# Bounding how many row gathers of the last head pair are in flight (one Trainium2 chip, 8 cores)

## The chip, the cores and the metric

The kernel runs one decoder layer on the 8 cores of one Trainium2 chip. Each core computes 32 of the 256 tokens by itself, reads the same weights from HBM as the others, and exchanges nothing with them. The metric is the device time of the slowest core in microseconds (us), as the median of several executions. The trace is of one profiled execution; its times count from the start of the core's span. The clock of TensorE (PE in the profile) is given as the granted share of its full 2.4 GHz, so 0.50 is the level of 1.2 GHz.

## The reference, cut to what matters

The layer has a token mixer (sparse attention and latent attention), a cross-attention, and a retrieval feed-forward (PEER). Only the end of the last one is touched here. For each token, each of 8 heads picks 16 of 16384 experts, and

```python
def chunk(args):
    x_c, e_c, g_c = args
    act = jax.nn.gelu(jnp.einsum('chkd,cd->chk', expert_u[e_c], x_c))
    return jnp.einsum('chk,chkd->cd', g_c * act, expert_v[e_c])
```

so that per token 128 rows of the table u (2048 floats, 8 KB each) are read and multiplied with the token's vector, and 128 rows of the table v are read and summed with the resulting weights. A residual, a layer norm and the store of the output follow.

## The kernel before, in words

All large inputs pass through a ring of 1 MB slots in SBUF. The first 185 places of the stream are weights; SyncE issues them in order, each when its slot is free. The last 64 places are gathers, issued by GpSimd (POOL in the profile) with one indirect DMA each (L1311): a gather fetches one row of 8 KB for each of the 128 partitions, 1 MB in all. The list GATHERED sets their order: for each of 4 pairs of heads, 8 gathers of table u and then 8 of table v. Below, u0 to u7 and v0 to v7 are the gathers of the last pair, unless another pair is named.

What each engine does with them:

- GpSimd issues the gathers in that order. Before the first u of a pair it waits until the experts of that pair are chosen, and before every gather for its slot (wait_slot_free): a slot that held rows of u is free when VectorE has multiplied them (semaphore dotted), one that held rows of v or weights when TensorE has used them (semaphore used). Nothing else holds a gather back, so up to 16 are outstanding.
- VectorE (DVE) waits for each gather of u and forms its dot products in one instruction (L1261), eight of them a pair. After the eighth, ScalarE computes the gelu (L971) and VectorE the weights and a block-diagonal matrix of them (L1264, L1269).
- TensorE waits for that matrix and then for each gather of v, and adds the rows up in a PSUM bank with 4 matmuls a gather, which the trace counts as 8 (L836).
- After the last gather's matmuls, VectorE, TensorE and ScalarE compute the layer norm (L1275 to L1287, L844, L973), and SyncE stores the result (L446).

The landing of a gather is counted on a semaphore of its slot, 16 for each gather (one from each of the core's 16 DMA engines). The function gather_landed waits until the count of the slot has reached the one that this gather brings; VectorE and TensorE call it before they read rows.

Of the kernel before, what the change touches and what calls it, by code (L numbers as in the profile page):

```python
# [43 lines left out]
PAIRS = PEER_HEADS // 2  # L44
# [54 lines left out]
WEIGHT_UNITS = len(STREAM)  # L99
# [24 lines left out]

GATHERED = [(pair, table, j) for pair in range(PAIRS) for table in "uv" for j in range(GATHERS)]
GATHER_UNIT = {g: WEIGHT_UNITS + n for n, g in enumerate(GATHERED)}

# [77 lines left out]
def layer_kernel(nc, a, out):  # L207
    ctx = ExitStack()
    with ctx:
# [164 lines left out]
        def wait_taken(eng, b, stage):  # L374

            eng.wait_ge(taken[b], use(b, stage) + 1)
# [14 lines left out]
        def dots_before(unit):  # L391

            return sum(g[1] == "u" for g in GATHERED[:unit - WEIGHT_UNITS + 1])

        def place(unit):

            return slots[SLOT[unit]]

        def wait_slot_free(eng, unit):

            last = FREE_AFTER[unit]
            if last < 0:
                return
            by_dve = 0 if last < WEIGHT_UNITS else dots_before(last)
            if last >= WEIGHT_UNITS and GATHERED[last - WEIGHT_UNITS][1] == "u":
                eng.wait_ge(dotted, by_dve)
            else:
                eng.wait_ge(used, last + 1 - by_dve)

        def gather_landed(eng, gather):  # L410

            unit = GATHER_UNIT[gather]
            before = SLOT[WEIGHT_UNITS:unit].count(SLOT[unit])
            eng.wait_ge(rows_in[SLOT[unit]], 16 * (before + 1))
            return place(unit)
# [14 lines left out]
        @block.sync  # L430
        def _(sp):

            sp.dma_start(x_all[:, :, :], a["x_all"]).then_inc(x_in, 16)
            sp.dma_start(x_own[:, :, :], a["x_own"]).then_inc(own_in, 16)
            for u in range(WEIGHT_UNITS):
                if u == MEM_FROM:

                    sp.wait_ge(used, max(n for n in range(u) if SLOT[n] in SLOT_MEM) + 1)
                    sp.dma_start(mem_t[:, :, :], a["mem_t"]).then_inc(mem_in, 16)
                wait_slot_free(sp, u)  # L440
                sp.dma_start(place(u), a["stream"][u, :, :]).then_inc(unit_in[SLOT[u]], 16)
                if u == 0:
                    for dst, src in const_loads:
                        sp.dma_start(dst, src).then_inc(const_in, 16)
            sp.wait_ge(normed, 1)
            sp.dma_start(out, res3[:, :]).then_inc(stored, 16)  # L446
            sp.wait_ge(stored, 16)
# [528 lines left out]
        def _(dve):  # L976
# [222 lines left out]
            def sixteen(lists):  # L1199

                for v, _, s in lists:
                    ins = dve.max(v[:, 0:8], s)
                chain.link(ins)
                for v, at, s in lists:
                    ins = dve.max_index(at[:, 0:8], v[:, 0:8], s)
                chain.link(ins)
                for v, _, s in lists:
                    ins = dve.match_replace(s, v[:, 0:8], s, -3e38)
                chain.link(ins)
                for v, _, s in lists:  # L1210
                    ins = dve.max(v[:, 8:16], s)
                chain.link(ins)
                for v, at, s in lists:
                    ins = dve.max_index(at[:, 8:16], v[:, 8:16], s)
                chain.link(ins)
# [73 lines left out]
        @block.gpsimd  # L1289
        def _(pool):  # L1290
            pool.memset(flat[:, :, :, :], 0.0).then_inc(cleared, 1)
            pool.memset(ones[:, :], 1.0).then_inc(cleared, 1)

            wait_taken(pool, "att0", "bias")
            pool.dma_start(bias_rows, bias_row[:, :]).then_inc(bias_out, 16)
            pool.wait_ge(bias_out, 16)
            for h in range(GRP):
                window = bass.AP(bias_rows.tensor, h * ROW, [[1, TOK], [GRP * ROW, STEPS], [1, T]])
                pool.dma_start(bias[h * TOK:(h + 1) * TOK, :, :], window).then_inc(bias_in, 16)

            pool.wait_ge(rope_ready, 1)
            wait_taken(pool, "att1", "kpet")
            for dst, src in late_loads:
                pool.dma_start(dst, src).then_inc(late_in, 16)
            for gather in GATHERED:
                pair, table, j = gather
                unit = GATHER_UNIT[gather]
                if table == "u" and j == 0:
                    pool.wait_ge(chosen, 2 * (pair + 1))
                wait_slot_free(pool, unit)  # L1310
                pool.indirect_dma_start(place(unit), None, a["peer_" + table],  # L1311
                                        bass.IndirectOffsetOnAxis(ap=experts[:, pair, j:j + 1], axis=0)
                                        ).then_inc(rows_in[SLOT[unit]], 16)
# [85 lines left out]
```

## Time and profile before

| what | us |
|---|---|
| median of 3 executions | 811.29 (810.49 to 812.55) |
| the profiled execution | 809.87 |
| its span on the slowest core (core 7) | 807.5 |
| fastest core (core 1) | 805.5 |
| busy: TensorE | 538.3 (67%) |
| busy: VectorE | 201.4 (25%) |
| busy: GpSimd | 97.3 (12%) |
| moved by DMA | 267.65 MB, mean 331 GB/s |

The profile's page has busy shares, the span in 40 equal slices (20.2 us each) with the busy share of the DMA engines and the rate in GB/s, the shares of the DMA queues, and the chain of work that ended last. The queries of the trace give instructions in order of time, with the idle time ahead of each and what ended it, and the busy times and the DMA rate of any stretch.

### The profile page before, as it was taken

How to read it: one execution, taken by the hardware profiler on the slowest of the kernel's cores; microseconds unless marked ns; L12 is line 12 of the kernel's file. 1: busy time of each engine (PE TensorE's matmuls, PEld its weight loads, DVE VectorE, ACT ScalarE, POOL GpSimd, SP SyncE). 2: the span in 40 equal slices, each digit the busy share in tenths (PEclk: the TensorE clock that was granted, in tenths of full speed). 3: DMA queues.
4: the chain of work that ended last, by engine and by line, in shares of the span. 5: the costliest groups of instructions: out<-in, count | busy, mean ns of one | idle time of the engine just before them, and what ended most of it. 6: DMA issues, size and time to landing. Idle time of an engine off the chain costs nothing.

```text
span 807.5 us, 7416 instructions; the slowest of 8 cores (805.5 to 807.5 us)
## 1 busy us (share of the span) xinstructions
PE 538.3 (67%) x3160; PEld 237.3 (29%) x3160; DVE 201.4 (25%) x471; ACT 57.0 (7%) x138; POOL 97.3 (12%) x80
## 2 busy tenths in 40 slices
PE   2999999789787775779878566695835042405134
PEld 2866753333342221247322101132422010000000
DVE  0101000220231110100100100145547954170531
ACT  0000000210321010000000000011202000000000
POOL 1000000001000000000000000000041687283000
PEclk9999999899997966779959555598867575555555
DMA  8999999999999999999999999999999999999993
GB/s 267 340 332 321 341 344 345 331 338 339 346 343 330 340 342 344 328 345 344 341 336 337 342 343 347 334 340 341 342 334 330 342 344 342 329 343 338 341 334 118
DMA packets 38160, 267.65 MB, mean 331 GB/s; under 512 B 4950, under 2 KB 5435, under 8 KB 6000
## 3 DMA queue, kind: packets, MB, share of 16 engines
q1 hardware_dynamic: 27936, 199.16, 72.6%
q0 software_dynamic: 9616, 67.85, 24.8%
q8 instruction: 25, 0.41, 0.2%
q10 hardware_dynamic: 576, 0.18, 0.1%
q14 instruction: 7, 0.06, 0.0%
HBM read 266.88 MB, written 0.28 MB: 331 GB/s over the span
## 4 chain that ended last, share of the span: by engine, by line
DMA 57%; PE 33%; DVE 6%; ACT 1%; issue 1%; SPq 0%; POOL 0%; POOLq 0%; DVEq 0%; ACTq 0%
DMA t_ring<-stream 33%; DMA t_ring<-peer_v,t_experts 16%; PE big L534 10%; PE big L547 9%; DMA t_ring_x<-stream 8%; PE acc L499 6%; PE big L836 2%; PE big L672 2%; DVE t_ring L1261 1%; PE acc L521 1%; PE fold L488 1%; DVE t_ring_x L1261 1%; DVE t_partial L993 0%; PE big L595 0%; DVE t_row_sums L1051 0%
## 5 line engine op out<-in xcount | busy, mean ns | idle before, releaser
L836 PE MATMUL big<-t_ring,t_diag 128*32 128x512 f32 x160 | 33.9, 948 | 114.1 <-DVE t_diag L1269 100.0
L1311 POOL DMA_INDIRECT t_ring<-peer_u,t_experts x20 | 31.6, 1578 | 424.4 <-PE acc L499 398.4
L499 PE MATMUL acc<-t_ring,t_x_own 128*32 128x512 f32 x432 | 64.4, 685 | 19.8 <-DMA t_ring<-stream 19.6
L993 DVE STREAM_TRANSPOSE t_partial<-acc 128x512 f32<-128x512 f32 (+1 forms) x37 | 25.9, 700 | 199.0 <-PE acc L499 178.4
L1261 DVE CUSTOM_DVE_ANT_0 t_ring<-t_ring,t_x_rep 128x2048 f32<-128x2048 f32 x20 | 45.7, 2292 | 64.2 <-DMA t_ring<-peer_u,t_experts 58.4
L534 PE MATMUL big<-t_x_all,t_ring 128*128 128x256 f32 x224 | 52.6, 395 | 0.0
L534 PEld LDWEIGHTS big<-t_x_all,t_ring 128*128 128x128 f32 x224 | 43.7, 198 | 9.8 <-issue 3.7
L836 PEld LDWEIGHTS big<-t_ring,t_diag 128*32 128x32 f32 x160 | 4.3, 132 | 141.5 <-DVE t_diag L1269 78.6
L547 PE MATMUL big<-t_ring,t_x_all 128*128 128x512 f32 x96 | 42.8, 599 | 0.0
L499 PE MATMUL acc<-t_ring,t_y_sum 128*32 128x512 f32 x88 | 20.4, 1018 | 11.9 <-DMA t_ring<-stream 11.0
L499 PE MATMUL acc<-t_ring,t_o_mla 128*32 128x512 f32 x104 | 19.7, 855 | 12.1 <-DMA t_ring<-stream 12.1
L1311 POOL DMA_INDIRECT t_ring<-peer_v,t_experts x20 | 23.1, 1154 | 35.7 <-PE big L836 20.8
L547 PEld LDWEIGHTS big<-t_ring,t_x_all 128*128 128x128 f32 x96 | 17.7, 190 | 25.1 <-issue 25.1
L672 PE MATMUL big<-t_ring,t_x_all 128*128 128x64 f32 x64 | 13.9, 422 | 16.0 <-DMA t_ring<-stream 16.0
L534 PE MATMUL big<-t_mem_t,t_ring 128*128 128x256 f32 x96 | 23.8, 410 | 1.0 <-DMA t_ring<-stream 1.0
L499 PEld LDWEIGHTS acc<-t_ring,t_x_own 128*32 128x32 f32 x432 | 10.4, 114 | 41.5 <-issue 28.6
L488 PE MATMUL fold<-t_partial,t_fold_m 128*32 128x128 f32 (+1 forms) x296 | 18.9, 331 | 4.0 <-DVE t_partial L993 4.0
L534 PEld LDWEIGHTS big<-t_mem_t,t_ring 128*128 128x128 f32 x96 | 19.6, 207 | 5.9 <-issue 3.0
L488 PEld LDWEIGHTS fold<-t_partial,t_fold_m 128*32 128x32 f32 x296 | 10.0, 132 | 37.2 <-issue 23.5
L499 PE MATMUL acc<-t_ring,t_x_t 128*32 128x512 f32 x112 | 16.4, 707 | 6.4 <-DMA t_ring<-stream 4.4
L499 PE MATMUL acc<-t_ring,t_o_nsa 128*32 128x512 f32 x104 | 16.4, 738 | 4.5 <-DMA t_ring<-stream 4.5
L1261 DVE CUSTOM_DVE_ANT_0 t_ring_x<-t_ring_x,t_x_rep 128x2048 f32<-128x2048 f32 x8 | 18.3, 2292 | 4.1 <-DMA t_ring_x<-peer_u,t_experts 4.0
(295 smaller groups left out, 595.2 us busy)
## 6 DMA issues: line engine op xcount, KB each, us to landing
t_ring<-stream SPq DMA_DIRECT2D x139, 1024.0 KB, 32.7
t_ring_x<-stream SPq DMA_DIRECT2D x18, 1024.0 KB, 32.9
t_ring_mem<-stream SPq DMA_DIRECT2D x14, 1024.0 KB, 32.3
t_ring_mid<-stream SPq DMA_DIRECT2D x4, 1024.0 KB, 30.0
t_ring_flat<-stream SPq DMA_DIRECT2D x4, 1024.0 KB, 32.2
t_ring_own<-stream SPq DMA_DIRECT2D x4, 1024.0 KB
t_x_all<-x_all SPq DMA_DIRECT2D x1, 2048.0 KB, 11.2
t_mem_t<-mem_t SPq DMA_DIRECT2D x1, 2048.0 KB, 31.6
```

The source lines that it names most:

```text
L488: mm = pe.matmul(dst[i * TOK:(i + 1) * TOK, 0:blocks * TOK], fold_m[:, :], turned[:, :, i, :], start=True, stop=True)
L499: mm = pe.matmul(acc[lit(name) % 2][j * TOK:(j + 1) * TOK, :], tokens[:, GRP * m + j, :], w[:, j * 512:(j + 1) * 512], start=m == 0, stop= ...
L521: mm = pe.matmul(acc[lit(name) % 2][j * TOK:(j + 1) * TOK, 0:CMP_HID], flat[:, kv, pos, :], w[:, i * CMP_HID:(i + 1) * CMP_HID], start=pos ...
L534: mm = pe.matmul(big[b // 2][:, b % 2 * T:(b % 2 + 1) * T], w[:, j * 512 + b * P:j * 512 + (b + 1) * P], x[:, k, :], start=k == 0 and b % ...
L547: mm = pe.matmul(big[t][:, :], x[:, k, t * P:(t + 1) * P], w[:, j * 512:(j + 1) * 512], start=k == 0, stop=k == KD - 1)
L672: mm = pe.matmul(big[0][:, t * ROPE:(t + 1) * ROPE], x_all[:, k, t * P:(t + 1) * P], w[:, k * P:k * P + ROPE], start=k == 0, stop=k == KD - 1)
L836: mm = pe.matmul(big[1][q * TOK:(q + 1) * TOK, :], diag[:, pair % 2, j, :], rows[:, q * 512:(q + 1) * 512], start=pair + j == 0, stop=pair ...
L993: dve.transpose(partial[:, n % 2, 0:cols], acc[n % 2][:, 0:cols]).then_inc(acc_taken[n % 2], 1)
L1261: dve.tensor_tensor_reduce(rows, rows, x2_rep[:, :], 1.0, 0.0, ALU.mult, ALU.add, dots[:, pair, j:j + 1]).then_inc(dotted, 1)
L1311: pool.indirect_dma_start(place(unit), None, a["peer_" + table], bass.IndirectOffsetOnAxis(ap=experts[:, pair, j:j + 1], axis=0)).then_inc ...
```

## The change

Before each gather of the last pair, GpSimd now waits, besides for the slot, for the landing of an earlier gather, found by a distance in the list of gathers: 5 for u0 to u3, 4 for u4 to u7, 3 for v0 to v3 and 2 for v4 to v7.

```diff
@@ -124,6 +124,7 @@
 GATHERED = [(pair, table, j) for pair in range(PAIRS) for table in "uv" for j in range(GATHERS)]
 GATHER_UNIT = {g: WEIGHT_UNITS + n for n, g in enumerate(GATHERED)}
+IN_FLIGHT = {"u": [5, 5, 5, 5, 4, 4, 4, 4], "v": [3, 3, 3, 3, 2, 2, 2, 2]}
@@ -1308,6 +1309,8 @@
                 if table == "u" and j == 0:
                     pool.wait_ge(chosen, 2 * (pair + 1))
                 wait_slot_free(pool, unit)
+                if pair == PAIRS - 1:
+                    gather_landed(pool, GATHERED[unit - WEIGHT_UNITS - IN_FLIGHT[table][j]])
                 pool.indirect_dma_start(place(unit), None, a["peer_" + table],
                                         bass.IndirectOffsetOnAxis(ap=experts[:, pair, j:j + 1], axis=0)
                                         ).then_inc(rows_in[SLOT[unit]], 16)
```

Written out, with "2:v3" for the gather v3 of the third pair (index 2):

| gather | u0 u1 u2 u3 | u4 u5 u6 u7 | v0 v1 v2 v3 | v4 v5 v6 v7 |
|---|---|---|---|---|
| waits for the landing of | 2:v3 2:v4 2:v5 2:v6 | u0 u1 u2 u3 | u5 u6 u7 v0 | v2 v3 v4 v5 |

## Rows read from the trace of the kernel before

**Rows 1.** Page, the span in 40 slices: TensorE clock, DMA share, rate.

```profile
PEclk9999999899997966779959555598867575555555
DMA  8999999999999999999999999999999999999993
GB/s 267 340 332 321 341 344 345 331 338 339 346 343 330 340 342 344 328 345 344 341 336 337 342 343 347 334 340 341 342 334 330 342 344 342 329 343 338 341 334 118
```

**Rows 2.** Chain that ended last, core 7, its end: start us, us, what.

```profile
751.67 46.32 DMA t_ring<-peer_v,t_experts
797.99 0.04 issue
798.04 1.98 PE big L836 x8
...
804.32 0.75 DVE t_res L1287
```

**Rows 3.** Busy time by stretch, core 7; last columns: TensorE clock, DMA share, GB/s.

```profile
760.00:786.00 26.00, 5.74 (x24) 0.61 (x24) 13.77 (x14) 1.49 (x2) 0.00 (x0) 0.50 1.00 337
...
788.00:790.00 2.00, 0.14 (x4) 0.00 (x0) 0.00 (x0) 0.00 (x0) 0.00 (x0) 1.00 0.92 307
790.00:792.00 2.00, 1.25 (x8) 0.16 (x8) 0.00 (x0) 0.00 (x0) 0.00 (x0) 0.77 0.79 274
792.00:794.00 2.00, 0.86 (x5) 0.20 (x8) 0.00 (x0) 0.00 (x0) 0.00 (x0) 0.50 0.50 209
794.00:796.00 2.00, 1.49 (x12) 0.20 (x8) 0.00 (x0) 0.00 (x0) 0.00 (x0) 0.50 0.35 147
796.00:798.00 2.00, 1.52 (x8) 0.00 (x0) 0.00 (x0) 0.00 (x0) 0.00 (x0) 0.50 0.11 45
```

**Rows 4.** Timeline of TensorE, core 7: 2:v3, 2:v6, v1, v3 and v7.

```profile
737.28 1.93 PE L836 MATMUL big<-t_ring_own,t_diag 128*32 128x512 f32 x8 [1.28 <-DMA t_ring_own<-peer_v,t_experts]
...
746.75 1.93 PE L836 MATMUL big<-t_ring,t_diag 128*32 128x512 f32 x8 [1.17 <-DMA t_ring<-peer_v,t_experts]
749.44 1.93 PE L836 MATMUL big<-t_ring,t_diag 128*32 128x512 f32 x8 [0.75 <-DMA t_ring<-peer_v,t_experts]
...
780.75 1.93 PE L836 MATMUL big<-t_ring_mem,t_diag 128*32 128x512 f32 x8 [1.46 <-DMA t_ring_mem<-peer_v,t_experts]
...
786.57 1.57 PE L836 MATMUL big<-t_ring_own,t_diag 128*32 128x512 f32 x8 [0.50 <-DMA t_ring_own<-peer_v,t_experts]
...
798.04 1.93 PE L836 MATMUL big<-t_ring,t_diag 128*32 128x512 f32 x8 [0.52 <-DMA t_ring<-peer_v,t_experts]
```

**Rows 5.** Timeline of GpSimd, core 7: issues of u0, u1, v6, v7.

```profile
706.79 2.71 POOL L1311 DMA_INDIRECT t_ring<-peer_u,t_experts  x1 [3.42 <-DVE t_dots L1261]
709.77 3.01 POOL L1311 DMA_INDIRECT t_ring_heads<-peer_u,t_experts  x1 [0.27 <-issue]
...
748.99 0.94 POOL L1311 DMA_INDIRECT t_ring<-peer_v,t_experts  x1 [2.17 <-PE big L836]
751.67 0.94 POOL L1311 DMA_INDIRECT t_ring<-peer_v,t_experts  x1 [1.75 <-PE big L836]
```

**Rows 6.** Timeline of VectorE, core 7: dots 2:u1, 2:u2, then u0, u7.

```profile
706.39 2.29 DVE L1261 CUSTOM_DVE_ANT_0 t_ring_heads<-t_ring_heads,t_x_rep 128x2048 f32<-128x2048 f32 x1 [0.38 <-DMA t_ring_heads<-peer_u,t_experts]
709.67 2.29 DVE L1261 CUSTOM_DVE_ANT_0 t_ring<-t_ring,t_x_rep 128x2048 f32<-128x2048 f32 x1 [0.97 <-DMA t_ring<-peer_u,t_experts]
...
752.74 2.29 DVE L1261 CUSTOM_DVE_ANT_0 t_ring<-t_ring,t_x_rep 128x2048 f32<-128x2048 f32 x1 [23.61 <-DMA t_ring<-peer_u,t_experts]
...
774.10 2.29 DVE L1261 CUSTOM_DVE_ANT_0 t_ring<-t_ring,t_x_rep 128x2048 f32<-128x2048 f32 x1 [0.42 <-DMA t_ring<-peer_u,t_experts]
```

**Rows 7.** First gather of all: its issue (timeline of GpSimd, core 7).

```profile
583.63 1.02 POOL L1311 DMA_INDIRECT t_ring<-peer_u,t_experts  x1 [397.84 <-PE acc L499]
```

**Rows 8.** DMA queues in 583.6 to 587.8, 587.8 to 588.3, 587.8 to 590.8: packets, MB, share.

```profile
q1 hardware_dynamic: 187, 1.36, 98.2%
...
q0 software_dynamic: 3, 0.02, 30.5%
...
q0 software_dynamic: 54, 0.44, 44.4%
```

**Rows 9.** Span and mean TensorE clock of three cores.

```profile
core 0: 807.4 us, clock 0.766
core 1: 805.5 us, clock 0.767
...
core 7: 807.5 us, clock 0.764
```

## Prediction, made before the changed kernel was run

> **What bounds the kernel now.** I read the page's 40 slices first: the DMA engines are nine tenths busy or more in every slice from the second to the last but one, at 320 to 347 GB/s, while TensorE in the last stage stands at 0.5 of its clock and waits [rows 1]. Then the end of the chain of waits: the last gather, v7, is issued at 751.67, lands 46.3 us later, and from the start of its matmuls at 798.04 to the end of the span at 807.5 nothing waits for DMA any more [rows 2]. In the timeline of TensorE every gather from v1 on starts its matmuls when it lands, and 1.93 us of matmuls fit into the gap to the next [rows 4]. So in the last 60 us the landing of v7 sets the end, and the 9.5 us behind it (matmuls, layer norm, store) don't depend on this change. The question is only when v7 lands.
>
> Next, how it lands, by the stretches of 2 us [rows 3]. In 760 to 786 all 16 DMA engines work, at 337 GB/s. From 788 on the share falls, 0.92, 0.79, 0.50, 0.35, 0.11, and is gone at 798. A gather gives each engine 8 of its 128 rows, so all have the same to do, yet some are done long before others. The shares sum to (0.92 + 0.79 + 0.50 + 0.35 + 0.11) x 2 = 5.3 us: the mean engine is done at 793.3, the last one **4.7 us** behind it. That is what could be won if all ended together, and it is what a bound on the gathers in flight acts on: an engine that is ahead finds its queue empty and stands still, and the others may use the rate that it leaves.
>
> Two rates follow. With all engines at work a gather takes 1.05 MB / 337 GB/s = 3.1 us. In 794 to 796 a share of 0.35 moves 147 GB/s, or 26.3 GB/s for an engine at work against 21.1 before; a row of 8 KB then takes 0.31 us, and 8 of them 2.5 us. So engines do get faster when others stand still, up to 1.25 times.
>
> **Part 1: the waits bind, and what is queued behind them.** u0 was issued at 706.79 [rows 5]; now it waits for 2:v3, whose matmuls start at 737.28 [rows 4]. The later issues move by a similar amount: v7 goes from 751.67 to the landing of v5. Behind the waiting instruction on GpSimd there are only the other gathers, and SyncE has nothing left but the store. No instruction is added on another engine; a passed wait costs GpSimd nothing that can be told in the rows.
>
> **Part 2: the step from one landing to a gather's own.** A bound of W in flight costs nothing as long as the time from the landing waited for to the gather's own is under W x 3.1 us. I build it from rows. From the semaphore to the start of the issue about 0.3 us: the matmuls that began at 749.44 end at 751.37, and v7's issue starts at 751.67 [rows 4, 5]. From the start of an issue to its first packet 4.2 us: the first gather of all is issued at 583.63, no packet of its queue is moved up to 587.8, and the first three come in the next half microsecond [rows 7, 8]. The 16 engines don't start at once (54 packets of the queue in 3 us, between those of the other queue): 0 to 1.2 us more, and I take 0.6, as the other queue is empty in the end. Then 2.5 us of rows at the fast rate, 3.1 at the slow. Sum 0.3 + 4.2 + 0.6 + 2.5 = **7.6 us**, with bounds of 7.0 and 8.8. For W = 5 and 4 (15.5 and 12.4 us) that is no loss, for W = 3 (9.3) neither, for W = 2 (6.2 us) it is one: 1.4 us for each step, and v4 to v7 are two such steps one behind the other.
>
> **Part 3: issues beside the dot products.** u0's issue took 2.71 us and u1's 3.01, v7's 0.94 [rows 5]. The long ones run beside dot products: those begin at 706.39 and 709.67, take 2.29 us [rows 6], and the issues end 0.8 us behind them, at 709.50 and 712.78. So an issue can't complete while a dot product runs. In the changed kernel u4 to u7, v0, v1 and v2 are released by landings of u, which release VectorE's dot product at the same moment. Such an issue ends 2.3 + 0.8 = 3.1 us behind the landing, not 0.3 + 0.94, and its step is 3.1 + (4.2 - 0.94) + 0.6 + 2.6 = **9.6 us**, bounds 9.0 and 10.4. With W = 4 it is hidden, with W = 3 it is just over 9.3.
>
> **Part 4: the engines drawn together.** With a bound W the engine ahead can't be further ahead than W x 3.1 less the step. At W = 5 that is about 8 us, at W = 4 with dot products 12.4 - 9.6 = 2.8. So by u7 the last engine should be 1.4 us behind the mean, and I add 0.6 for what isn't made up yet: 2.0 in place of 4.7. Between full recovery (1.0) and none (4.7) I take 2.0 because the fast rate of 26.3 GB/s leaves the late engines enough room to make up 2.7 us in the 25 us of the u gathers.
>
> **The sum.** u7 landed at 774.10 [rows 6]; now 774.1 - 4.7 + 2.0 = 771.4. v2 waits for it: 781.0. v4 waits for v2: 788.6. v6 waits for v4: 796.2. v7 is one gather behind v6, 2.5 to 3.1 us, 2.8: **799.0**, against 798.04 before, so +1.0 us. (The other chain, u5, v0, v3, v5, v7, ends at 797.6.) In words: 3.6 us are won up to v3 and about as much, and one more, is given back by two steps of 7.6 us and one of 9.6. Against the profiled execution 809.87 + 1.0 = 810.9; it was 1.4 below the median, so the median goes to 811.3 + 1.0 = **812.3**. With the lower bounds of every term, 774.1 - 4.7 + 1.0 + 9.0 + 7.0 + 7.0 + 2.5 = 795.9, it is -2.1; with the upper ones and no recovery, 774.1 + 10.4 + 8.8 + 8.8 + 3.1 = 805.2, it is +7.2. The other cores end within 2.0 us of core 7 [rows 9] and go the same way.
>
> **The rivals.** *Slower, at 815.0.* The late engines are late through something of their own and gain nothing when others stand still. Then u7 still lands at 774.1, and the same steps give 774.1 + 9.6 + 7.6 + 7.6 + 2.8 = 801.7, +3.7 us. Its place is the stretch u4 to v7; it decides if the last engine is still over about 4 us behind the mean at u7. For it: the share of 1.00 with 337 GB/s says that the engines are busy, not that they are held up by one another. Against it: the faster rows of 794 to 796, which could however come from other cores ending at the same time.
>
> *Faster, at 807.6.* The step at W = 2 is under 6.2 us, because the first packet comes sooner when few others are on the way; 4.2 us was seen only with the other queue full. Then nothing is given back, and v7 lands about 1 us behind the mean of 793.3, at 794.3: -3.7 us. The row of the first gather speaks against it: no packet at all for 4.2 us.
>
> A rule of the Trainium skill bears on this. The page DMA: Bandwidth & Descriptors, section Anatomy of one DMA, fits a transfer issued by GpSimd with 2.0 us and its bytes over 436 GB/s, and its section Latency and other measured facts says that the fixed part is smaller the lighter HBM is loaded. As an estimate from that page, 1 MB would take 4.4 us, two in flight would be enough to keep the engines at work, and the result would be the faster rival's. The trace's 4.2 us ahead of the first packet doesn't agree with it, at full load; no row shows it at light load.
>
> *No effect, at 811.3.* The waits pass at once. Only if landings came far earlier than the matmuls at 737.28 suggest, which the idle time ahead of them (1.28 us, ended by the DMA) excludes nearly.
>
> **Chances.** Forecast 0.50 (its own range 809.2 to 814.0), slower 0.28, faster 0.20, no effect 0.02. What a measurement of this kernel can tell from no change is about 0.3%, 2.4 us, so the bounds are 808.9 and 813.7. The forecast gives 0.44 within them, 0.05 above and 0.01 below; the slower rival 0.25 above and 0.03 within; the faster one 0.19 below and 0.01 within. Together faster 0.20, within 0.50, slower 0.30. The range leaves out half of the faster rival and the upper third of the slower one: 807.6 to 816.3.
>
> **What the changed profile would show.** GpSimd's issue of u0 at about 737, those of u4 to v2 each about 3 us long, those of v3 to v7 0.94. The dot products of the last pair a little earlier, u7 near 771. The gaps of TensorE between v3 and v7 uneven, pairs of landings close together with 7 to 8 us from each landing to the next but one. The DMA share below 0.9 from about 775 on, and its fall at the end within 3 us in place of 10. The forecast is wrong if the landings of v3 to v7 come every 3 us or less (the step is shorter: faster), or if u7 stays at 774 (nothing is recovered: slower), or if the share is already low in the stretch of u0 to u3, which would mean that even 5 in flight are too few.

## The result, and the profile after

The changed kernel takes 815.47 us (median of 7 runs, 813.65 to 828.56) where the kernel before takes 812.36 (7 runs); the ratio is 1.004, with a 95% interval of 1.003 to 1.005. So it is **slower by about 3.2 us**. The forecast was 812.3, +1.0 us. In some executions, whatever the kernel, the cores of one die (cores 0 to 3 or 4 to 7) show a lower granted clock and take some us longer; the ratios leave out the strongest of these, and below a mean "on undisturbed dies" counts only the dies whose four cores all show a clock above 0.75.

The spans of three cores, and the end of the chain that ended last (start us, us, what), of the changed kernel:

```profile
core 1: 807.0 us, clock 0.772
core 2: 811.7 us, clock 0.771
...
core 7: 807.5 us, clock 0.768
```

```profile
777.66 9.81 DMA t_ring_own<-peer_v,t_experts
787.48 0.02 issue
787.52 0.72 issue
788.24 7.85 DMA t_ring<-peer_v,t_experts
796.09 0.02 issue
796.13 0.50 issue
796.63 0.22 POOLq L210
796.85 5.34 DMA t_ring<-peer_v,t_experts
802.20 0.04 issue
802.24 1.98 PE big L837 x8
```

Where the chain of before had one transfer of 46.3 us that was issued long ahead [rows 2], this one has issue, landing, issue, landing: v3, v5, v7, each 0.7 us behind the landing that it waits for. GpSimd's own instructions on the same core (u0, u4, v2, v4 to v7):

```profile
738.90 0.94 POOL L1314 DMA_INDIRECT t_ring<-peer_u,t_experts  x1 [35.02 <-DMA t_ring_own<-peer_v,t_experts]
...
754.54 2.48 POOL L1314 DMA_INDIRECT t_ring_x<-peer_u,t_experts  x1 [5.51 <-DMA t_ring<-peer_u,t_experts]
...
774.15 2.17 POOL L1314 DMA_INDIRECT t_ring_mem<-peer_v,t_experts  x1 [0.30 <-issue]
...
785.78 0.94 POOL L1314 DMA_INDIRECT t_ring<-peer_v,t_experts  x1 [7.19 <-DMA t_ring_mem<-peer_v,t_experts]
788.24 0.94 POOL L1314 DMA_INDIRECT t_ring<-peer_v,t_experts  x1 [1.52 <-DMA t_ring_own<-peer_v,t_experts]
793.16 0.94 POOL L1314 DMA_INDIRECT t_ring<-peer_v,t_experts  x1 [3.98 <-DMA t_ring<-peer_v,t_experts]
796.85 0.94 POOL L1314 DMA_INDIRECT t_ring<-peer_v,t_experts  x1 [2.76 <-DMA t_ring<-peer_v,t_experts]
```

u0 is issued at 738.9 on this core where it was 706.8 on core 7 before, and v7 at 796.9 where it was 751.7 [rows 5]: the waits do bind. TensorE's matmuls of v2 to v7, which start when the gather lands:

```profile
785.07 1.94 PE L837 MATMUL big<-t_ring_mem,t_diag 128*32 128x512 f32 x8 [2.87 <-DMA t_ring_mem<-peer_v,t_experts]
787.52 1.62 PE L837 MATMUL big<-t_ring_own,t_diag 128*32 128x512 f32 x8 [0.52 <-DMA t_ring_own<-peer_v,t_experts]
792.44 1.94 PE L837 MATMUL big<-t_ring,t_diag 128*32 128x512 f32 x8 [3.30 <-DMA t_ring<-peer_v,t_experts]
796.13 1.94 PE L837 MATMUL big<-t_ring,t_diag 128*32 128x512 f32 x8 [1.76 <-DMA t_ring<-peer_v,t_experts]
799.79 1.93 PE L837 MATMUL big<-t_ring,t_diag 128*32 128x512 f32 x8 [1.73 <-DMA t_ring<-peer_v,t_experts]
802.24 1.93 PE L837 MATMUL big<-t_ring,t_diag 128*32 128x512 f32 x8 [0.51 <-DMA t_ring<-peer_v,t_experts]
```

From v3 to v7 it takes 14.7 us here; on core 7 of the kernel before it took 11.5 [rows 4]. The stretches of 2 us of the same core, which answer to [rows 3] (last columns: TensorE clock, DMA share, GB/s):

```profile
765.00:780.00 15.00, 1.93 (x8) 0.23 (x8) 9.46 (x10) 1.49 (x2) 8.13 (x5) 0.50 0.97 314
...
786.00:788.00 2.00, 1.48 (x12) 0.20 (x8) 0.00 (x0) 0.00 (x0) 0.72 (x1) 0.50 0.03 12
788.00:790.00 2.00, 1.14 (x8) 0.00 (x0) 0.00 (x0) 0.00 (x0) 0.94 (x1) 0.83 0.64 188
790.00:792.00 2.00, 0.00 (x0) 0.00 (x0) 0.00 (x0) 0.00 (x0) 0.00 (x0) 1.00 0.93 377
792.00:794.00 2.00, 1.56 (x8) 0.20 (x8) 0.00 (x0) 0.00 (x0) 0.84 (x1) 0.53 1.01 401
794.00:796.00 2.00, 0.37 (x4) 0.00 (x0) 0.00 (x0) 0.00 (x0) 0.09 (x1) 0.50 0.49 111
796.00:798.00 2.00, 1.87 (x8) 0.20 (x8) 0.00 (x0) 0.00 (x0) 0.94 (x1) 0.50 0.84 303
```

The slow fall from 0.92 to 0.11 is gone, so the engines do end together; in its place there are holes (0.03 of the time busy in 786 to 788, 0.49 in 794 to 796) between bursts of up to 401 GB/s.

To compare landings without one core's chance, the table averages over the 8 cores: the start of the dot product of u7 and of the matmuls of v3 and v7, read from each core's timeline.

| us | u7 | v3 | v7 | v3 to v7 |
|---|---|---|---|---|
| before | 773.9 | 786.8 | 797.6 | 10.8 |
| changed | 771.9 | 785.1 | 800.0 | 14.9 |

Up to v3 the change wins 1.7 us, and over the last four gathers it loses 4.1. The experiments are about these two numbers.

Where the early part is won can be seen in the dot products of u1 and u4 (core 2), which start when the gather has landed:

```profile
756.98 2.29 DVE L1262 CUSTOM_DVE_ANT_0 t_ring_heads<-t_ring_heads,t_x_rep 128x2048 f32<-128x2048 f32 x1 [0.76 <-DMA t_ring_heads<-peer_u,t_experts]
...
764.66 2.29 DVE L1262 CUSTOM_DVE_ANT_0 t_ring_x<-t_ring_x,t_x_rep 128x2048 f32<-128x2048 f32 x1 [0.17 <-DMA t_ring_x<-peer_u,t_experts]
```

In the mean of the cores u1 to u4 land 2.5 us apart (755.1 to 762.7), where it was 3.1 us in the kernel before (755.5 to 764.7). While the early engines are held back, the late ones do get faster.

### The profile page after: what moved, and what is told of

Same layout as the page of the kernel before. It is cut to its first block, busy times and chain, and to the rows that moved or that the text cites. A ratio compares the mean times of both kernels' runs of the same rounds, so it can differ in the third digit from the quotient of the medians.

```text
span 811.7 us, 7431 instructions; the slowest of 8 cores (807.0 to 811.7 us)
## 1 busy us (share of the span) xinstructions
PE 539.1 (66%) x3160; PEld 236.5 (29%) x3160; DVE 201.1 (25%) x471; ACT 56.8 (7%) x138; POOL 97.8 (12%) x80
## 4 chain that ended last, share of the span: by engine, by line
DMA 58%; PE 32%; DVE 5%; SPq 2%; ACT 1%; issue 1%; POOL 1%; POOLq 0%; DVEq 0%; ACTq 0%
DMA t_ring<-stream 32%; DMA t_ring_own<-peer_v,t_experts 11%; PE big L535 10%; PE big L548 9%; DMA t_ring_x<-stream 9%; PE acc L500 6%; DMA t_ring<-peer_u,t_experts 3%; DMA t_ring<-peer_v,t_experts 3%; PE big L673 2%; SPq L442 2%; DVE t_ring L1262 1%; PE big L837 1%; PE acc L522 1%; PE fold L489 1%; DVE t_ring_x L1262 1%
## 5 line engine op out<-in xcount | busy, mean ns | idle before, releaser
L1314 POOL DMA_INDIRECT t_ring<-peer_v,t_experts x20 | 25.6, 1278 | 43.4 <-PE acc L500 13.1
L500 PE MATMUL acc<-t_ring,t_o_mla 128*32 128x512 f32 x104 | 20.4, 882 | 11.8 <-DMA t_ring<-stream 11.8
L500 PE MATMUL acc<-t_ring,t_x_t 128*32 128x512 f32 x112 | 18.5, 771 | 7.4 <-DMA t_ring<-stream 5.4
```

The lines of the kernel that those rows point to most:

```text
L500: mm = pe.matmul(acc[lit(name) % 2][j * TOK:(j + 1) * TOK, :], tokens[:, GRP * m + j, :], w[:, j * 512:(j + 1) * 512], start=m == 0, stop= ...
```

## The experiments

All of them change the waits on landings, and two also hold VectorE back. Beside the ratio to before (95% interval), the text gives the mean of the 8 cores' spans, averaged over the runs that the ratio takes, against the same of the kernel before on the same chip; it is quieter than the slowest core (standard error 0.1 to 0.5 us). The changed kernel's second measurement, the two with an edit at the dot products and the one with the bounds 5 and 4 ran on a chip on which the kernel before takes 822.8 us; beside the others it takes 811.4 to 812.4, so each kernel is compared with the kernel before on its own chip. A table at the end of this section has the means on undisturbed dies.

**One bound for all, and only the last bound.** Three edits of the changed kernel, the first:

```diff
-IN_FLIGHT = {"u": [5, 5, 5, 5, 4, 4, 4, 4], "v": [3, 3, 3, 3, 2, 2, 2, 2]}
+IN_FLIGHT = {"u": [5] * 8, "v": [5] * 8}
```

> Every gather of the last pair waits for the landing 5 ahead of it, with no smaller bound later. Theory A (drawing the 16 DMA engines together is worth what the last engine is behind the mean, and the loss of the changed kernel comes from steps of 8 us and more against bounds of 2 to 4): 5 gathers are 15.5 us, the steps 8 to 10, so nothing is held up and the spread of the engines shrinks from some 10 us to 6 or 7: 1 to 2 us faster than before. Theory B (the late engines gain nothing when others stand still): no change, 0 us. Theory C (any landing wait on GpSimd costs, whatever the bound): 1 us or more slower.

Measured: 1.0006 (0.9977 to 1.0036), mean span 806.7 against 807.0. That is less than the 1 to 2 us that theory A asks for, and none of the loss of theory C. Theory B gave the number; on undisturbed dies it is 806.0 against 806.5, so a gain of half a microsecond is possible. The second edit:

```diff
+IN_FLIGHT = {"u": [5, 5, 5, 5, 4, 4, 4, 4], "v": [3] * 8}
```

> The changed kernel with v4 to v7 bounded at 3 in place of 2. If the two steps of the bound 2 are the whole loss (theory A1), v7 lands 12 us behind v3 in place of 14.5: some 3 us faster than the changed kernel, level with before or up to 1 us faster. If the bounds of 4 and 3 beside the dot products lose as well (theory A2), it stays 0 to 1 us slower than before. If the bound of 2 costs nothing, it is like the changed kernel, 3 us slower than before.

Measured: 1.0041 (1.0016 to 1.0067), mean span 808.4 against 807.0, +1.5 us. In the profiled execution u7, v3 and v7 stand at 771.9, 785.4 and 797.6 in the mean of the cores: v3 to v7 takes 12.2 us in place of 14.9, and v7 lands as in the kernel before. So the bound of 2 costs about 2.7 us against that of 3. The 1.5 us of the mean span are no cost of the bounds of 4 and 3: on undisturbed dies it is 806.6 against 806.5. That is what theory A1 asks for. This run also shows what becomes of the early gain: u7 is 2.0 us earlier than before, v3 1.4, v7 not at all. The third:

```diff
+IN_FLIGHT = {"u": [0] * 8, "v": [0, 0, 0, 0, 2, 2, 2, 2]}
...
-                if pair == PAIRS - 1:
+                if pair == PAIRS - 1 and IN_FLIGHT[table][j]:
```

> Only v4 to v7 wait, for the landing 2 ahead; all other gathers are issued as in the kernel before. v3 then lands late, as before (786.6 on core 7), or 1 us earlier, and two steps of 6 to 7.6 us follow where 11.5 us passed before. Theory A1 (the loss sits in the bound of 2): 1 to 3 us slower than before. If the loss sits in the waits of u and v0 to v3 alone (the opposite): no slower than before.

Measured: 1.0081 (1.0049 to 1.0112), mean span 811.1 against 807.0, +4.2 us. The loss is in the bound of 2, and the bounds ahead of it aren't needed for it; that it is larger without them isn't shown (3.6 us on undisturbed dies, where the changed kernel has 3.3). On core 0 of this kernel v3, v4 and v7 start at

```profile
787.98 1.93 PE L837 MATMUL big<-t_ring_own,t_diag 128*32 128x512 f32 x8 [1.38 <-DMA t_ring_own<-peer_v,t_experts]
791.75 1.93 PE L837 MATMUL big<-t_ring,t_diag 128*32 128x512 f32 x8 [1.84 <-DMA t_ring<-peer_v,t_experts]
...
802.57 1.93 PE L837 MATMUL big<-t_ring,t_diag 128*32 128x512 f32 x8 [1.53 <-DMA t_ring<-peer_v,t_experts]
```

v3 lands as late as before, and 14.6 us follow. The 1 to 3 us that I had expected were too few.

**The step by itself.** All of u and v at 1:

```diff
+IN_FLIGHT = {"u": [1] * 8, "v": [1] * 8}
```

> Every gather of the last pair waits for the landing just ahead of it, one in flight, so that each landing-to-landing step stands alone in the trace. From the changed kernel's lone issue of v7 (issued 796.85, landed 802.2) and 0.7 us from a landing to the next issue I expect 6.1 us for a step of v, and 7.5 us for one of u, whose issue runs beside a dot product. Sum some 60 us slower. My prediction's terms would give 7.6 and 9.6 us; the estimate from the Trainium skill's page DMA: Bandwidth & Descriptors stands by itself: 4.4 us and the 0.7 us ahead of the issue, 5.1 us.

Measured: 873.3 us, 61 us more. The timeline of core 1 has the matmuls of v6, the issue of v7 and its matmuls:

```profile
851.88 1.94 PE L837 MATMUL big<-t_ring,t_diag 128*32 128x512 f32 x8 [4.31 <-DMA t_ring<-peer_v,t_experts]
852.60 0.94 POOL L1314 DMA_INDIRECT t_ring<-peer_v,t_experts  x1 [5.31 <-DMA t_ring<-peer_v,t_experts]
...
858.08 1.94 PE L837 MATMUL big<-t_ring,t_diag 128*32 128x512 f32 x8 [4.26 <-DMA t_ring<-peer_v,t_experts]
```

A step alone is 851.88 to 858.08, 6.2 us: 0.7 to the issue and 5.5 from the issue to the landing. Beside dot products, the landings on core 1 come 7.6 to 8.0 us apart, a little more than the 7.5 expected. The DMA queue of v7, from its issue at 852.6 on (40 slices of 0.055 us):

```profile
GB/s 0 0 0 0 0 0 0 0 0 0 0 0 0 0 0 0 0 0 0 0 0 0 0 0 0 0 0 0 0 298 447 447 298 298 149 149 0 0 298 149
```

The first packet moves 29 slices, 1.6 us, behind the issue; in [rows 7, 8], with the queue of the weights at work 98% of the time, it was 4.2. So the price that I took for the wait ahead of the first packet doesn't hold with empty queues. (That row is the first gather of the whole kernel; no run separates the load from a cost of the first use.) With two in flight the lone step doesn't apply either: v4 to v6 on core 2 of the changed kernel is 799.79 - 792.44 = 7.4 us, because the rows of v5 are moved in between.

The page DMA: Bandwidth & Descriptors of the Trainium skill (section Anatomy of one DMA) gives 2.0 us and the bytes over 436 GB/s, 4.4 us for 1 MB as an estimate. The trace's 5.5 us from issue to landing, with the issue itself in it, is a quarter more; that the fixed part falls with the load of HBM, as its section Latency and other measured facts says, goes the same way as 1.6 against 4.2 us, though these two are only the time ahead of the first packet.

**The issues beside the dot products.** VectorE is held until GpSimd has issued what the landing of u releases (GpSimd tells of it with a small memset; the new semaphore `issued` and the tile `mark` are left out here):

```diff
+ISSUE_FIRST = [("u", 4), ("u", 5), ("u", 6), ("u", 7), ("v", 0), ("v", 1), ("v", 2)]
+DOT_AFTER = {0: 1, 1: 2, 2: 3, 3: 4, 5: 5, 6: 6, 7: 7}
...
                     rows = gather_landed(dve, (pair, "u", j))
+                    if pair == PAIRS - 1 and j in DOT_AFTER:
+                        dve.wait_ge(issued, DOT_AFTER[j])
...
                                         ).then_inc(rows_in[SLOT[unit]], 16)
+                if pair == PAIRS - 1 and (table, j) in ISSUE_FIRST:
+                    pool.memset(mark[:, (n := ISSUE_FIRST.index((table, j))):n + 1], 0.0).then_inc(issued, 1)
```

It ran with the waits of the changed kernel and with v4 to v7 at 3, beside the changed kernel itself.

> The changed kernel itself, as the measure for the three others on the same chip: ratio to before 1.004, as in its first measurement (1.003 to 1.005).

> The changed kernel, but the dot products of u0 to u3 and u5 to u7 wait until GpSimd has issued the gather that their landing releases. Those issues should take 0.94 us in place of 2.4, and the step be 1.4 us shorter. Theory P (the issues beside dot products are what the stretch from u4 to v3 loses, 2.9 us of mean landing at v3): v3 lands 1.5 to 2.5 us earlier than in the changed kernel and the ratio falls to about 1.001 to 1.002. Theory Q (they are hidden by the bounds of 4 and 3; the loss there is that every core holds its requests back): v3 lands within 0.5 us of the changed kernel's and the ratio stays at 1.004.

> The same edit on the kernel with v4 to v7 bounded at 3, which was 0.4% slower than before. Theory P: the issues beside dot products were its whole loss, so the ratio is 0.999 to 1.001. Theory Q: it stays at 1.003 to 1.004.

Measured: the changed kernel again 1.0047 (1.003 to 1.0063), mean span 820.8 against 817.4; issue first 1.005 (1.003 to 1.0069), 820.5; issue first with 3 to the end 1.0018 (0.9992 to 1.0044), 818.0. On core 5 of the first of the two the edit works for only three of the seven issues (u4, u5 and v1, under 1 us), as the delayed dot products meet the next issues (u4, u5 and u7):

```profile
759.27 0.94 POOL L1320 DMA_INDIRECT t_ring_x<-peer_u,t_experts  x1 [4.80 <-DMA t_ring<-peer_u,t_experts]
...
762.61 0.98 POOL L1320 DMA_INDIRECT t_ring<-peer_u,t_experts  x1 [2.29 <-DMA t_ring_heads<-peer_u,t_experts]
...
767.98 2.33 POOL L1320 DMA_INDIRECT t_ring<-peer_u,t_experts  x1 [0.91 <-DMA t_ring_x<-peer_u,t_experts]
```

So the changed kernel's loss isn't moved by it: the number of theory Q for the first of the two. The second is inconclusive: its interval holds both theories, and on undisturbed dies its base had no loss that the edit could take away. What the long issues cost stays open, since the edit shortened only some of them. Of Q's reason, that every core holds its requests back, neither run is a test.

**Is a drawing together worth anything?** The bounds that are longer than their steps:

```diff
+IN_FLIGHT = {"u": [5] * 8, "v": [4] * 8}
```

> u0 to u7 wait for the landing 5 ahead, v0 to v7 for that 4 ahead: no step is longer than its bound (12.4 us against 8 to 9.6), and the engines are drawn together to a spread of some 4 us. Theory A (the drawing together is worth what the last engine catches up, some 3 us, where no bound is shorter than its step): the mean of the cores' spans is 1.5 to 3 us below that of before, the ratio 0.997 to 0.999. Theory B (what is won within a core is lost again because requests held back leave their share of HBM to other cores, so that the slowest core gets later): the mean falls by 1 us or less and the ratio is 1.000 to 1.003.

Measured: 1.0009 (0.9986 to 1.0032), mean span 817.2 against 817.4. That is the number of theory B; on undisturbed dies the mean is 0.9 us lower (816.1 against 817.0, standard error 0.4), also less than theory A asks for. Whether the slowest core gets later, as theory B says, can't be told within an interval of 2 us to either side. Then three more, a bound of 4 or of 8 on the gathers of the last three pairs (`if pair >= 1:` ahead of the wait), and 4 on v0 to v7 alone:

> A bound of 4 on all gathers of the last three pairs (48 gathers), so that the engines go in step for some 150 us. In the changed kernel the DMA engines were busy 0.96 to 0.98 of the time in 765 to 780 and moved 305 GB/s where the kernel before moved 338. Theory S (engines that go in step move less: a row of 8 KB takes longer): the rate stays at some 305 to 320 GB/s through the whole stretch with a share near 0.97, and the kernel is 8 to 12 us slower than before. Theory T (the loss is a single one, paid while the early engines are held back, as much as the spread that is taken away): the rate is back near 338 GB/s after the first 10 gathers, and the time is 0 to 1 us off before.

> A bound of 8 on the same 48 gathers. 8 gathers are 25 us and a step at most 10, so the engines may be 15 us apart and aren't drawn together; only the number of gathers outstanding falls from some 15 to 8. Theories S and T: no change, 337 to 340 GB/s and 0 us. If fewer outstanding gathers alone cost rate: over 3 us slower.

> Only v0 to v7 wait, for the landing 4 ahead; the u gathers are issued as before. The engines are drawn together only in the last 25 us. Theory S: they are in step only for the last gathers, so little rate is lost and most of the last engine's lag is won: 1 to 2 us faster than before, 0.998. Theory T: what is won is paid at once by the idle time of the early engines: 1.000.

Measured: 0.9994 (0.997 to 1.0018), 1.0005 (0.9979 to 1.0031) and 0.9994 (0.9963 to 1.0026); mean spans 807.3, 807.7 and 807.1 against 807.5. The first fits theory T and excludes S. The second shows that fewer outstanding gathers alone cost no 3 us; S and T said the same of it. The ratio of the third holds both, but the 1 to 2 us of theory S are missing in its mean span too. The stretches of the kernel with 4 on three pairs, core 5 (last columns: DMA share, GB/s), show it:

```profile
620.00:640.00 20.00, 0.41 (x1) 0.00 (x0) 19.34 (x44) 3.38 (x6) 0.00 (x0) 0.57 1.00 342
640.00:650.00 10.00, 2.09 (x12) 0.67 (x16) 8.06 (x13) 0.21 (x1) 3.59 (x3) 0.50 0.51 185
650.00:660.00 10.00, 7.76 (x56) 1.96 (x48) 4.14 (x3) 0.00 (x0) 5.43 (x4) 0.82 0.98 316
660.00:670.00 10.00, 0.00 (x0) 0.00 (x0) 7.05 (x7) 0.00 (x0) 7.25 (x4) 0.52 1.00 322
670.00:700.00 30.00, 12.90 (x56) 1.44 (x56) 8.32 (x13) 0.21 (x1) 14.39 (x11) 0.50 0.99 342
...
790.00:800.00 10.00, 6.25 (x28) 0.60 (x24) 0.00 (x0) 0.00 (x0) 0.17 (x1) 0.50 0.92 324
```

The early engines are held back once, in 640 to 650, where half the time is idle; from 670 on the rate is that of before with 4 in flight, and at the end the share is still 0.92 in 790 to 800, where on core 7 of the kernel before it was 0.35. But the landings stay where they were. In the mean of the cores u0, u7, v3 and v7 start at 752.8, 774.4, 786.7 and 798.6, in the kernel before at 752.6, 773.9, 786.8 and 797.6. The engines are drawn together: the 16 counts of one gather on its semaphore, one from each engine, lie some 2 us apart where they lay 10 apart before.

Why is nothing left of it? The late engines get faster while the early ones stand still, but they do so in both kernels. Here it is at the start: by the same counts, in the mean of the cores, the landings from v4 of the first pair to u0 of the second follow each other by 2.4 to 2.8 us, then by 3.1 and more. In the kernel before it is at the end: v3 to v7 takes 10.8 us, the last two steps 2.4 each, where the kernels with bounds of 3 or 4 need 11.8 to 12.2. The pause of the early engines is moved, not removed. Why all 16 together make no more than some 340 GB/s was not varied.

**The paces of the bounds, in one trace.**

```diff
+IN_FLIGHT = {1: 4, 2: 3, 3: 2}
...
+                if pair >= 1:
+                    gather_landed(pool, GATHERED[unit - WEIGHT_UNITS - IN_FLIGHT[pair]])
```

> The bound is 4 on the second pair's 16 gathers, 3 on the third's and 2 on the last's, so that one trace shows the pace under each. The pace without a bound is 3.1 us a gather. From the steps of the changed kernel (7.4 us for v under a bound of 2, 9.0 to 9.5 us beside dot products) the account says: bound 4, 3.1 us; bound 3, 3.1 to 3.3 us; bound 2, 4.5 us a gather of u and 3.7 us a gather of v, so that the last pair takes 65 us in place of 50 and the kernel is 15 us slower. If it is being in step that slows the engines, and not the step against the bound, the paces of bound 3 and 4 are as slow as that of 2.

One execution took 844.2 us, the kernel before beside it 817.7. Cores 4 to 7, an undisturbed die in both, take 824.6 to 829.8 us against 807.5 to 812.7, 18 us more in the mean where 15 were expected. On core 5 the matmuls of v7 of the pairs with 4, 3 and 2:

```profile
702.34 1.94 PE L837 MATMUL big<-t_ring,t_diag 128*32 128x512 f32 x8 [0.89 <-DMA t_ring<-peer_v,t_experts]
...
753.35 1.94 PE L837 MATMUL big<-t_ring,t_diag 128*32 128x512 f32 x8 [1.67 <-DMA t_ring<-peer_v,t_experts]
...
815.11 1.93 PE L837 MATMUL big<-t_ring,t_diag 128*32 128x512 f32 x8 [1.23 <-DMA t_ring<-peer_v,t_experts]
```

The 16 gathers with a bound of 3 take 51.0 us, 3.2 each; the 16 with 2 take 61.8 us, 3.9 each (u 4.0, v 3.7). Expected were 3.1 to 3.3, and 4.5 for u and 3.7 for v. For 4 the kernel with 4 on three pairs gives the pace: 3.1. So it is the step against the bound that costs, and not being in step.

The means of the undisturbed dies' spans (us, standard error of a difference 0.3 to 0.5), beside those of the kernel before on the same chip:

| kernel | mean | before | difference |
|---|---|---|---|
| changed kernel, again | 820.3 | 817.0 | +3.3 |
| issue first | 820.0 | 817.0 | +2.9 |
| only v4 to v7 at 2 | 810.1 | 806.5 | +3.6 |
| 3 to the end | 806.6 | 806.5 | +0.1 |
| issue first, 3 to the end | 817.0 | 817.0 | 0.0 |
| all 5 | 806.0 | 806.5 | -0.5 |
| 5 and 4 | 816.1 | 817.0 | -0.9 |
| 4 on v0 to v7 alone | 807.2 | 807.3 | -0.1 |
| 4 on three pairs | 807.2 | 807.3 | -0.1 |
| 8 on three pairs | 807.6 | 807.3 | +0.3 |

Every kernel of the table with the bound of 2 loses about 3 us or more, and no other does.

## Why the prediction was right or wrong

The direction and the mechanism of the loss (steps longer than the bound of 2) were right and the range held the result, but the likeliest case was too low: +1.0 us was forecast, within what a measurement tells from no change, and the interval of 1.003 to 1.005 lies at or above that bound. The cases above it had been given 0.30.

- **What bounds the kernel, and the waits (part 1).** Right: the landing of v7 sets the end, u0 is issued 31 us later in the mean of the cores, and nothing else is queued behind GpSimd's waits.
- **What could be won (the 4.7 us of the opening, part 4).** Half right up to u7, and wrong as a gain: this is the step that failed. The late engines do catch up when others stand still (u1 to u4 land 2.5 us apart), and u7 comes 2.0 us earlier where I had 2.7. But I took the distance of the last engine from the mean as a reserve that could be won at the end. Four kernels whose bounds are longer than their steps (all 5; 5 and 4; 4 on v; 4 on three pairs) shrink or end the spread and gain at most a microsecond: 1.0006, 1.0009, 0.9994, 0.9994. The faster rows at the end of the kernel before, from which I had the 1.25, were this catching up itself: its last four gathers take 10.8 us, 2.7 each, and with bounds of 3 or 4 they take 11.8 to 12.2. In the changed kernel v3 lands 1.7 us earlier where I had 3.6; with 3 to the end the same early gain is gone at v7, so it is lent from the end.
- **The step (part 2).** The size was about right for two in flight, by errors that cancel. I had 7.6 us. On core 2 v2 to v4 takes 792.44 - 785.07 = 7.4, v4 to v6 the same, and v7 follows after 2.5 where I had 2.8; in the mean of the cores it is 6.9, 7.6 and 3.0. From the landing to the issue it is 0.7 us, not 0.3, and the 4.2 us ahead of the first packet were measured at a load that this stretch no longer has, while the rows of the gather ahead, still in the queues, were no term of mine.
- **The issues beside dot products (part 3).** The mechanism was right (2.2 to 2.5 us long, all seven), the size of the step too small: on core 2 v2 is waited for from 773.23, where u7's dot product starts, to 785.07, 11.8 us against 9.6, in the mean of the cores 10.6. The issue itself ends 3.1 us behind the landing, at 774.15 + 2.17 = 776.3, as I had it, although GpSimd was with the issue of v1 for the first 0.6 of them. What I had too small is the time from there to the landing, 8.8 us against 6.5: v0 and v1, which land at 777.03 and 780.26, are still ahead of v2. Whether the length of the issues costs time stayed open.
- **The sum.** In the mean of the cores: u7 2.0 us earlier (I had 2.7), and from u7 to v7 28.1 us where it had been 23.7 and I had 27.6. So +2.4 us in the two profiled executions. The mean of the cores' spans gives 3.4 on the second chip (820.8 against 817.4).
- **What the changed profile would show.** Right were u7 near 771 (771.9), the short issues from v3 on, and the fall at the end. The long issues are 2.2 to 2.5 us, not 3. The DMA share doesn't fall below 0.9 from 775 on: on core 2 it is 0.96 in 775 to 780 and 0.97 in 780 to 783, and the rate falls instead, to 300 and 240 GB/s; 0.87 comes in 783 to 786.
- **The rivals.** The slower one (+3.7 us) came nearest in size, but by a premise that is wrong: the late engines do gain when others stand still, and u7 didn't stay at 774. That nothing of it is left at the end is another reason than the rival's. The faster one falls: even where nothing is given back to steps, at most a microsecond is won.

## What to carry to other kernels

When 16 engines share a transfer and end apart, the time in which the early ones stand idle at the end is not by itself time that can be won: the late ones may already be faster by it, and a pause of the early ones at another place only moves that. One run with a loose bound shows it. A bound on transfers in flight is free as long as it is longer than one step from landing to landing under load, here 4 transfers of 3.1 us against steps of 7 to 10, and it costs about the difference for every step that is longer. If slots have to be saved, 4 gathers in flight are as good as 15 here.

## What the runs showed that I had not expected

- The first packet of a gather moves 1.6 us after the start of its issue when nothing else is on the way; the 4.2 us of the first gather were seen with the queue of the weights full.
- An engine released by a landing starts at once when it is VectorE or TensorE (within 0.1 us), GpSimd only after 0.7 us (v5 and v7 of the chain above: the landing at 796.09, the issue at 796.85).
- After the early engines have been held back, the engines are busy 0.98 to 1.00 of the time and move 316 to 322 GB/s for some 20 us before they are back at 342 (650 to 700 above); in 765 to 780 of the changed kernel it is 314 at a share of 0.97, on core 2. Why a row takes longer there was not tried.
